# Twelve tiles of an MLP in groups of three, three and six instead of six and six

**Profile.** The page is one execution under the profiler, slowest core; times in us unless marked ns, Lnnn a source line. Parts: engine busy times, 40 slices in busy tenths (PEclk is TensorE's granted clock), DMA queues, the critical chain, the costliest instruction groups (busy, mean ns, idle before and its releaser), DMA issues.

```text
span 2764.5 us, 53313 instructions; the slowest of 8 cores (2743.2 to 2764.5 us)
## 1 busy us (share of the span) xinstructions
PE 2472.7 (89%) x15968; PEld 1426.3 (52%) x16249; DVE 1518.7 (55%) x3176; ACT 1331.5 (48%) x3322; POOL 844.0 (31%) x1288
## 2 busy tenths in 40 slices
PE   2658899999999999999999999989898789999898
PEld 1325566565555555555555555545454445555454
DVE  0324466555555567555666555455465445567556
ACT  1535555555655533455555534444356655543312
POOL 2423322333333310334443312323344454320000
PEclk9879999999999999999999999989999989999999
DMA  8967637579667886689969662273235322245622
GB/s 141 143 103 151 188 136 187 150 191 198 135 140 138 210 211 212 159 208 189 168 150 215 169 225 91 72 222 108 87 108 174 107 85 85 61 119 163 202 95 96
DMA packets 268404, 414.15 MB, mean 150 GB/s; under 512 B 73200, under 2 KB 189088, under 8 KB 258336
## 3 DMA queue, kind: packets, MB, share of 16 engines
q1 hardware_dynamic: 170160, 334.44, 37.2%
q0 software_dynamic: 97968, 76.29, 22.8%
HBM read 405.04 MB, written 143.65 MB: 198 GB/s over the span
## 4 chain that ended last, share of the span: by engine, by line
PE 67%; ACT 9%; issue 7%; DMA 7%; DVE 5%; POOL 4%; ACTq 0%; SPq 0%; DVEq 0%; POOLq 0%
PE MB L1197 18%; PE MB L1205 17%; PE FB L977 14%; PE BB L1110 5%; DMA w_in_sb<-w_in 2%; PE FB L998 1%; PE FB L1022 1%; PE BB L982 1%; POOL ft L1839 1%; ACT uT L1450 1%; PE FB L1024 1%; PE BB L1078 1%; PE FB L1029 1%; PE MB L1007 1%; DMA hTm<-hp 1%
## 5 line engine op out<-in xcount | busy, mean ns | idle before, releaser
L1197 PE MATMUL MB<-hTm,wu 128*128 128x384 bf16 (+4 forms) x4608 | 711.5, 300 | 47.3 <-DMA hTm<-hp 39.5
L1205 PE MATMUL MB<-wd,uT 128*128 128x512 bf16 (+1 forms) x2716 | 701.7, 383 | 32.6 <-DVE xacc L1689 10.1
L1689 DVE SCALAR_TENSOR_TENSOR xacc<-MB,r2t,xacc 128x512 f32<-128x512 f32 (+1 forms) x720 | 531.3, 745 | 143.9 <-PE MB L1205 133.0
L977 PE MATMUL FB<-w_in_sb,hT 128*128 128x512 bf16 (+1 forms) x2433 | 554.3, 370 | 54.7 <-DMA w_in_sb<-w_in 41.3
L1682 DVE TENSOR_TENSOR uT<-uT 128x384 bf16<-128x384 bf16 (+4 forms) x576 | 263.1, 459 | 598.6 <-ACT uT L1450 596.3
L1197 PEld LDWEIGHTS MB<-hTm,wu 128*128 128x128 bf16 x4608 | 424.1, 99 | 276.2 <-issue 70.9
L1450 ACT ACTIVATE uT<-MB 128x384 bf16<-128x384 f32 (+4 forms) x576 | 245.1, 427 | 515.4 <-PE MB L1197 513.2
L1205 PEld LDWEIGHTS MB<-wd,uT 128*128 128x128 bf16 (+1 forms) x2880 | 269.0, 100 | 289.6 <-issue 49.3
L977 PEld LDWEIGHTS FB<-w_in_sb,hT 128*128 128x128 bf16 x2504 | 243.7, 99 | 301.7 <-issue 77.0
L1230 ACT ACTIVATE ft<-FB,sstat 128x512 f32<-128x512 f32 x135 | 92.8, 687 | 243.7 <-PE FB L977 238.7
L1110 PE MATMUL BB<-w_o_sb,tq 128*128 128x512 bf16 x695 | 168.9, 385 | 5.1 <-ACT tq L1375 2.8
(11 more groups left out here) (210 smaller groups left out, 3474.9 us busy)
## 6 DMA issues: line engine op xcount, KB each, us to landing
wu<-w_ub SPq DMA_DIRECT2D x136, 512.0 KB, 5.0
wd<-w_db SPq DMA_DIRECT2D x68, 1024.0 KB, 6.2
X<-x SPq DMA_DIRECT2D x53, 512.0 KB, 5.1
xp<-X SPq DMA_DIRECT2D x45, 512.0 KB, 4.6
xacc<-xp SPq DMA_DIRECT2D x43, 512.0 KB, 6.1
w_ub<-w_up POOLq DMA_DIRECT2D x40, 512.0 KB, 15.4
w_db<-w_dn POOLq DMA_DIRECT2D x20, 1024.0 KB, 23.5
x<-xacc SPq DMA_DIRECT2D x32, 512.0 KB, 4.8
```

The costliest lines, as they stand in the source:

```text
L977: ins = e.matmul(FB[fb % 2][:, 0:c1 - c0], lhsT=hT[:, kc, :], rhs=w_in_sb[:, kc, c0:c1], start=(kc == 0), stop=(kc == 7))
L1197: ins = e.matmul(MB[m % 3][:, 0:ntok], lhsT=wu[:, kc, f0:f0 + 128], rhs=hTm[:, kc, s['c0']:s['c0'] + ntok], start=(kc == 0), stop=(kc == 7))
L1205: ins = e.matmul(MB[m % 3][0:np_, :], lhsT=uT[s['ui']][:, fc, s['off']:s['off'] + np_], rhs=wd[:, fc, half * 512:(half + 1) * 512], start= ...
L1689: e.scalar_tensor_tensor(out=xh, in0=MB[m % 3][0:np_, :], scalar=r2t[0:np_, t['g']:t['g'] + 1], in1=xh, op0=ALU.mult, op1=ALU.add).then_in ...
```

**Starting point.**

| | before |
|---|---|
| time, median of 3 runs | 2774.18 us |
| profiled execution, slowest core: span | 2764.5 us |
| spans of the 8 cores | 2743.2 to 2764.5 us |
| TensorE (PE) busy | 2472.7 us, 89% |
| VectorE (DVE) busy | 1518.7 us, 55% |
| ScalarE (ACT) busy | 1331.5 us, 48% |
| GpSimd (POOL) busy | 844.0 us, 31% |
| granted TensorE clock, slowest core | 0.968 |
| moved by DMA | 414.15 MB, mean 150 GB/s |

**Reference program.**

```python
D_MODEL, DEPTH, D_FF = 1024, 2, 4096
for l in range(DEPTH):
    h = rms_norm(x, attn_norm[l])
    mix, nk, nv, ns = mixer(h, ...)   # window attention beside a gated linear recurrence
    x = x + jnp.einsum('ble,ed->bld', mix, w_o[l])
    h = rms_norm(x, mlp_norm[l])
    u = jnp.square(jax.nn.relu(jnp.einsum('bld,df->blf', h, w_up[l])))
    x = x + jnp.einsum('blf,fd->bld', u, w_down[l])
return rms_norm(x, final_norm), ...
```

**Modification.** The 12 MLP tiles of the last part were two groups of six. They are now groups of three, three and six tiles: there is one more group, so ten in all, and the list of rates at which weights are cast gets one more entry, 0 (no cast left to make there). The order of all steps is made anew from this.

```diff
-GROUPS = (3, 3, 5, 6, 5, 6, 5, 6, 6)
-CAST_RATE = (0, 1, 2, 2, 2, 1, 3, 3, 0)
+GROUPS = (3, 3, 5, 6, 5, 6, 5, 3, 3, 6)
+CAST_RATE = (0, 1, 2, 2, 2, 1, 3, 3, 0, 0)
```

**Predicted.** The prediction took TensorE to bound the kernel nearly everywhere; its terms, -30 (hole filled), -4 (clock), +14 (narrow chunks) and +20 (new hole), summed to 0, so 2774 us, between 2746 and 2800.

**After the run.** Change in run time: +2.4%.

The changed kernel is slower: 1.0236 times the time before, 95% interval 1.0166 to 1.0305, some 65 us. Executions in which the cores of one die ran at a lower clock are left out of every ratio here, and such dies out of every median over dies; the two undisturbed executions took 2833.79 and 2851.5 us. The median core of a die took 2828.7 us (over six dies), where the kernel before took 2757.9 and 2759.1 us in the two sets of executions beside the experiments. In the profiled execution the spans of the cores went from 2743.2 to 2764.5 us to 2819.4 to 2850.4 us.

A forecast was written before the change was run, and what follows sets the result against it.

The forecast's parts named there:

- TensorE bounds the last part, with a hole of 41 us from 2100 to 2300 us where a group of six waits for tiles: Last part, 2100 to 2300 us: TensorE 41 us idle, up matmuls absent while a group of six waits for tiles four to six.
- The moved work fills some 30 of these 41 us: Last part, 2100 to 2300 us: MLP work moved from the late stretch fills some 30 of 41 idle us, -30 us.
- Narrow chunks cost 14 us: Up matmuls in chunks of 256 and 128 columns instead of 384: 54 ns more for six tiles, 256 times, 14 us.
- The second stream of weights is hidden: MLP weights of the last part are streamed once more, 16 MB, which the DMA queues should hide.
- The work is missing under the sample tile, 20 us of new hole: Sample tile's sixteen chained steps, some 5 us each: MLP work done early is missing there, an estimated 20 us hole.
- A fuller TensorE wins a few us of clock: Old hole, 2100 to 2300 us, granted clock 0.93 and 0.90: fuller TensorE may win a few us, -4 in the sum.
- The strongest way to slower, a starved sample tile and waits at new groups, 30 us more: Sample stretch starved over its tail, waits for weights and transposed activations at group starts: 2804 us; slower by over 1%, chance 0.16.

**Why the prediction was wrong.**

I forecast no change within 1%, at 2774 us, between 2746 and 2800. Measured was a slowdown by 2.36%, with the interval from 1.7% to 3.1%, about 65 us.

**Main cause.** With groups of three, TensorE is busy with MLP work before the sample tile for 82 us more (100.1 to 181.7 us on core 2, part of it the price of narrow chunks), and for 60 us less under and right after it (108.2 to 47.6 us). Before that tile, this work displaced the mixer rather than filling idle time: the stage up to the sample tile's first state load grew from 369.5 to 439.0 us, and TensorE's idle time in it did not fall, 53.6 us before and 60.5 after. Under the sample tile's 16 chained steps the work was then missing: TensorE idle went from 0.5 to 43.8 us, which is 43 of the 65 us lost; some 37 of it on core 2 are waits for VectorE inside the steps. Dealing the MLP out more slowly, with the groups kept at three, three and six, brought that idle time down to 11.4 us, the ratio from 1.0236 to 1.0177 and the median core of a die from 2828.7 to 2801.1 us. So the missing work is shown as a cause, by 28 us with a standard error of 4 by the cores and as much by the stages; by the ratios alone it would be 16 us and not clear of their intervals.

**The rest is a cost of groups of three themselves.** Holding the second chunk of the first group of three back until the sixth tile was ready left the kernel at 1.0224, with 20.5 us idle under the steps and a stage of 124.5 us where the kernel before took 98.4. With the slower dealing, 37 us of the 65 are left by the stages. About 9 of them are TensorE busy, which fits the narrow chunks: these alone cost 10.8 us (1.0039, interval 1.0019 to 1.0058). The other 27.5 are TensorE idle, 10.9 us more than before under the steps and 14.5 us more right after them. On core 2 it waited 15.5 us for the sample tile's transposed activations, where it had been 9.2, and under the steps 5.0 us for up weights, where it had been nothing. Why these waits are longer with groups of three is not shown: no run takes them away.

Step by step:

- *TensorE bounds the last part, with a hole of 41 us from 2100 to 2300 us where a group of six waits for tiles.* Right in the main, and three-tile groups did run up matmuls there (47.2 us of them, before the change 15.2). But they had been wholly absent only from 2125 to 2150 and from 2175 to 2250 us, and what TensorE waited for from 2200 to 2300 us was above all the mixer: 11.6 of its 20 idle us were waits for one of ScalarE's results (`pT`).
- *The moved work fills some 30 of these 41 us.* This step failed first: the term of -30 us came out at +7, as TensorE's idle time up to the sample tile's first state load rose from 53.6 to 60.5 us. On core 2 the hole shrank by 13 us (from 41.1 to 28.1 us idle), and 16.1 us more idle time opened between 2300 and 2500 us; over the 400 us TensorE was idle for 54.3 us before and 57.3 after. The prediction took a hole as a place that work can be put into. But all engines take a static order, and MLP steps set between mixer steps also delay the mixer's own chain: in these 400 us the MLP's matmuls rose from 133.2 to 166.6 us busy while all others fell from 212.5 to 176.1. One stall can be read directly: the new first chunk of two tiles stands in TensorE's order before its activations have landed, and TensorE waited 10.2 us in two waits for them between 2090 and 2200 us, where it had waited 1.5 us:

```profile
PE MB L1197 <- DMA hTm<-hp: 10.2, 2, 8.2
```

- *Narrow chunks cost 14 us.* Right in size: splitting the chunks alone cost 10.8 us. TensorE's busy time from the first load for the twelve tiles on rose by 15.1 us, but that is not the narrow chunks alone: under the 16 steps the granted clock of core 2 was 0.75, where it had been 1.00.
- *The second stream of weights is hidden.* Right in the main: with seven eighths of the second group's up weights and three quarters of its down weights not moved, the ratio was 1.0246, within its interval the same as 1.0236, and the median core of a die took 2822.0 us, 7 less than with the change with a standard error of 4.
- *The work is missing under the sample tile, 20 us of new hole.* The mechanism was right, the term less than half of its true size: 43 us. The sum lets the stage shrink by the part of the missing work that does not turn into idle time; it did not. Its MLP work fell from 85.9 to 47.6 us on core 2, and it grew from 98.4 to 112.0 us. The steps were put at some 5 us each with MLP work between; they had taken 6.2 us (98.4 over 16) and take 4.9 us without any, 78 us in all, of which TensorE is busy for 30. So some 48 us of idle time stand there unless MLP work is spread over all 16 steps. The change packs what is left into the first half: TensorE was busy for 22 of 25 us at first, and for 8.6 of 25 near the end.
- *A fuller TensorE wins a few us of clock.* In the old hole the granted clock of core 2 went from 0.93 and 0.90 to 0.91 and 0.98, but in the new one, from 2500 to 2700 us, it stood at 0.84 and 0.76. The mean clock of that core fell from 0.968 to 0.956.
- *The strongest way to slower, a starved sample tile and waits at new groups, 30 us more.* The direction is what happened, at twice the size; slower by over 1% had been given a chance of 0.16. The starved tile was the larger part. On core 2 the waits for transposed activations rose only from 11.8 to 17.2 us over the last part, and TensorE waited for no weights in it.

A rival that fell: the sample tile's state loads stand in one queue behind the group's stores and accumulator loads, 15 and 16 us apart at worst. With them issued from another engine the stage of 16 steps shortened by 4 us only, TensorE idled in it for 40.5 us, and the median core of a die took 2827.6 us, as with the change (2828.7).

**What to carry to other kernels.**

In a static order, an idle stretch of the bounding engine is not free room: work moved into it also delays the chain that made the hole. Before counting on it, ask what the moved work covered where it came from, and whether the dependent chain there can run shorter without it; here 38 us less work gave a stage that was 14 us longer. After a change of grouping, set the dealing rates anew and judge by stages cut at common events, with busy and idle time apart.

**What the runs showed of the hardware.**

The granted clock went with TensorE's idle time: with the 16 steps run without MLP work, TensorE was busy for 30.0 of 80.3 us and the mean clock was 0.50, its lower level (1.2 GHz), where before the change, with TensorE busy for 97.1 of the 99 us, it was 1.00 (2.4 GHz). Moving the issue of the 256 KB state loads from SyncE to GpSimd raised their median time to landing from 4.0 to 6.1 us in the same stage on core 2.
